# Stick-breaking values as the stationary operand, with 256 moving columns of turned weights

### Which function is being tuned?

```python
def block_bounds():
    bounds = [(0, N_META)]                       # N_META = 16
    for s in range(0, SEQ, BLOCK_Q):             # SEQ = 1024, BLOCK_Q = 128
        bounds.append((N_META + s, N_META + min(SEQ, s + BLOCK_Q)))
    return bounds

def stick_breaking_block(qb, kb, vb, start, end):
    z = jnp.einsum('bhqd,bhkd->bhqk', qb[:, :, start:end], kb[:, :, :end]).astype(jnp.float32)
    z = z / math.sqrt(HEAD_DIM)                  # HEAD_DIM = 64, 16 heads
    strict = jnp.arange(end)[None, :] < jnp.arange(start, end)[:, None]
    log_1m = jnp.where(strict, jax.nn.log_sigmoid(-z), 0.0)
    rcum = lax.cumsum(log_1m, axis=3, reverse=True)
    excl = jnp.concatenate([rcum[..., 1:], jnp.zeros_like(rcum[..., :1])], axis=-1)
    log_a = jax.nn.log_sigmoid(z) + excl
    a = jnp.where(strict, jnp.exp(log_a), 0.0)
    return jnp.einsum('bhqk,bhkd->bhqd', a.astype(vb.dtype), vb[:, :, :end])

# reference(), its one layer: h is the 16 meta tokens and x, 1040 rows of 1024
hn = rmsnorm(h, norm_mix_g[layer])
proj = hn @ w_in[layer]
qa, ka, va, qb, kb, vb, ga, gb = jnp.split(proj, split_idx, axis=-1)
...
for (s0, e0) in bounds:
    outs_a.append(diff_attn_block(qa, ka, va, lam, s0, e0))
    outs_b.append(stick_breaking_block(qb, kb, vb, s0, e0))
oa = jnp.concatenate(outs_a, axis=2)
ob = jnp.concatenate(outs_b, axis=2)
oa = rmsnorm(oa, subln_g[layer]) * (1.0 - lam_init)
oa = oa.transpose(0, 2, 1, 3).reshape(B, L, D_DIFF)
ob = ob.transpose(0, 2, 1, 3).reshape(B, L, D_SB)
ua = oa @ w_out_a[layer]
ub = ob @ w_out_b[layer]
merged = jax.nn.sigmoid(ga) * ua + jax.nn.sigmoid(gb) * ub
h = h + merged @ w_out[layer]
hm = rmsnorm(h, norm_mlp_g[layer])
h = h + jnp.square(jax.nn.relu(hm @ w_up[layer])) @ w_down[layer]
...
return rmsnorm(h, norm_final_g)[:, N_META:]
```

### What does the change do?

For the stick-breaking heads the operands of the product with the values swap places. Before, a 128-column tile of turned weights is stationary (low, then high) and 128 columns of one head's values (64 high, 64 low) move. After, those 128 value columns are stationary, and the low and high tiles of turned weights move together as 256 columns. The result is transposed: partitions 0 to 63 are the head's channels from the high values, 64 to 127 from the low ones, with two column halves for the two parts of the weights. Both heads now use the same 256 columns of PSUM. VectorE folds the two column halves (fold_b), ScalarE copies the lower 64 partitions to the upper place (shift_b), VectorE adds the two (sum_b), and the rows lie in the array outs as the finish stage wants them, so that its transposes of them go. Head A's product is as before.

```diff
-        v = s.sb("v", [P, KEY_TILES, 2, 2, P], F32R)
+        v = s.sb("v", [P, KEY_TILES, 4, 2, HD], F32R)
-        at_hi, at_lo = s.sb("at_hi", [P, 2, TILE_GROUP * P], F32R), s.sb("at_lo", [P, 2, TILE_GROUP * P], F32R)
+        at = s.sb("at", [P, 2, 2, TILE_GROUP * P], F32R)
...
-        def b_sums(x):
-
-            return ps[:, O_BANK, 2 * P:4 * P].rearrange("p (h x c) -> p h x c", h=2, x=2)[:, :, x, :]
+        def head_a(x):
+
+            return ps[:, O_BANK, 0:2 * P].rearrange("p (h x c) -> p h x c", h=2, x=2)[:, :, x, :]
+
+        def fold_place(h):
+
+            return junk[:, (2 * h) * P:(2 * h + 1) * P], junk[0:HD, (2 * h + 1) * P:(2 * h + 2) * P]
 
@@ -506,16 +511,18 @@
                     if what == "A" and g == 0:
                         if u:
                             pe.wait_ge(o_summed, u)
+                    if what != "A" and g == 0 and (u or what == "B1"):
+                        pe.wait_ge(b_folded, 2 * u + int(what[1]))
                     for x in range(TILE_GROUP):
-                        t = g * TILE_GROUP + x
+                        t, q = g * TILE_GROUP + x, slice(x * P, (x + 1) * P)
                         if what == "A":
-                            out, val = ps[:, O_BANK, 0:2 * P], v[:, t, 0, :, :].rearrange("p x c -> p (x c)")
+                            out, val = ps[:, O_BANK, 0:2 * P], v[:, t, 0:2, :, :].rearrange("p h x c -> p (h x c)")
+                            pe.matmul(out, at[:, ring, 1, q], val, start=(t == 0), stop=False)
+                            mm = pe.matmul(out, at[:, ring, 0, q], val, start=False, stop=(t == KEY_TILES - 1))
                         else:
-                            h = int(what[1])
-                            out = ps[:, O_BANK, (2 + h) * P:(3 + h) * P].rearrange("p (x c) -> p x c", c=HD)
-                            val = v[:, t, 1, :, h * HD:(h + 1) * HD]
-                        pe.matmul(out, at_lo[:, ring, x * P:(x + 1) * P], val, start=(t == 0), stop=False)
-                        mm = pe.matmul(out, at_hi[:, ring, x * P:(x + 1) * P], val, start=False, stop=(t == KEY_TILES - 1))
+                            out = ps[:, O_BANK, 2 * P:4 * P].rearrange("p (x c) -> p x c", x=2)
+                            val = v[:, t, 2 + int(what[1]), :, :].rearrange("p x c -> p (x c)")
+                            mm = pe.matmul(out, val, at[:, ring, :, q], start=(t == 0), stop=(t == KEY_TILES - 1))
                     mm.then_inc(valued, 1)
...
-                    act.activation(v[0:m, t, :, 0, :], ps[0:m, product_no(u, P_V + t) % 3, 0:2 * P].rearrange("p (b c) -> p b c", c=P),
+                    act.activation(v[0:m, t, :, 0, :], ps[0:m, product_no(u, P_V + t) % 3, 0:2 * P].rearrange("p (b c) -> p b c", c=HD),
...
-                    act.activation(at_hi[:, no % 2, :], ps[:, T_BANK, 0:TILE_GROUP * P], ACT.Copy).then_inc(t_hi_done, 1)
+                    act.activation(at[:, no % 2, 0, :], ps[:, T_BANK, 0:TILE_GROUP * P], ACT.Copy).then_inc(t_hi_done, 1)
...
+                def shift_b(u, h):
+                    whole, low = fold_place(h)
+                    act.wait_ge(b_folded, 2 * u + h + 1)
+                    if u:
+                        act.wait_ge(b_summed, 2 * (u - 1) + h + 1)
+                    act.activation(low, whole[HD:P, :], ACT.Copy).then_inc(b_shifted, 1)
+
                 def out_part(u):
 
-                    act.wait_ge(valued, 3 * GROUPS * (u + 1))
+                    act.wait_ge(b_folded, 2 * u + 2)
                     act.wait_ge(q_roped, min(u + 2, UNITS))
                     if u:
                         act.wait_ge(o_summed, u)
-                    act.activation(o_part[:, 0, :], ps[:, O_BANK, P:2 * P], ACT.Copy, scale=z_inv[:, 0:1])
-                    act.activation(o_part[:, 1, :].rearrange("p (h c) -> p h c", c=HD), b_sums(1), ACT.Copy).then_inc(o_parted, 1)
+                    act.activation(o_part[:, 0, :].rearrange("p (h c) -> p h c", c=HD), head_a(1), ACT.Copy, scale=z_inv[:, 0:1]).then_inc(o_parted, 1)
...
                     keys_a_high(u, 2)
                     keys_b_high(u, 1)
+                    shift_b(w, 0)
                     turned_high(w, "B1", 1)
                     keys_b_high(u, 2)
                     turned_high(w, "B1", 2)
@@ -774,6 +790,7 @@
                     values_high(u, 0)
                     values_high(u, 1)
                     out_part(w)
+                    shift_b(w, 1)
                     exp(u, 0)
                     values_high(u, 2)
...
-                    dve.tensor_tensor(at_lo[:, ring, :], ps[:, T_BANK, 0:TILE_GROUP * P], at_hi[:, ring, :], ALU.subtract).then_inc(t_lo_done, 1)
+                    dve.tensor_tensor(at[:, ring, 1, :], ps[:, T_BANK, 0:TILE_GROUP * P], at[:, ring, 0, :], ALU.subtract).then_inc(t_lo_done, 1)
...
-                    dve.scalar_tensor_tensor(out=outs[:, 0, u * P:(u + 1) * P], in0=ps[:, O_BANK, 0:P], scalar=z_inv[:, 0:1], in1=o_part[:, 0, :],
-                                             op0=ALU.mult, op1=ALU.add)
-                    dve.tensor_tensor(outs[:, 1, u * P:(u + 1) * P].rearrange("p (h c) -> p h c", c=HD), b_sums(0),
-                                      o_part[:, 1, :].rearrange("p (h c) -> p h c", c=HD), ALU.add).then_inc(o_summed, 1)
+                    dve.scalar_tensor_tensor(out=outs[:, 0, u * P:(u + 1) * P].rearrange("p (h c) -> p h c", c=HD), in0=head_a(0), scalar=z_inv[:, 0:1],
+                                             in1=o_part[:, 0, :].rearrange("p (h c) -> p h c", c=HD), op0=ALU.mult, op1=ALU.add).then_inc(o_summed, 1)
+
+                def fold_b(u, h):
+
+                    whole, _ = fold_place(h)
+                    dve.wait_ge(valued, VALUE_NO[u, f"B{h}", GROUPS - 1] + 1)
+                    if u:
+                        dve.wait_ge(b_shifted, 2 * (u - 1) + h + 1)
+                        dve.wait_ge(b_summed, 2 * (u - 1) + h + 1)
+                    dve.tensor_reduce(whole, ps[:, O_BANK, 2 * P:4 * P].rearrange("p (x c) -> p c x", x=2), AXX, ALU.add).then_inc(b_folded, 1)
+
+                def sum_b(u, h):
+                    whole, low = fold_place(h)
+                    dve.wait_ge(b_shifted, 2 * u + h + 1)
+                    dve.tensor_tensor(outs[h * HD:(h + 1) * HD, 1, u * P:(u + 1) * P], whole[0:HD, :], low, ALU.add).then_inc(b_summed, 1)
...
                     times_cos(u, 2)
                     keys_a_low(u, 1)
                     turned_low(w, "B1", 0)
+                    fold_b(w, 0)
                     add_sin(u, 2)
                     keys_b_low(u, 0)
                     keys_a_low(u, 2)
                     keys_b_low(u, 1)
+                    sum_b(w, 0)
                     turned_low(w, "B1", 1)
                     keys_b_low(u, 2)
                     turned_low(w, "B1", 2)
@@ -1047,7 +1086,9 @@
                     row_max(u, 0)
                     values_low(u, 0)
                     values_low(u, 1)
+                    fold_b(w, 1)
                     out_sum(w)
+                    sum_b(w, 1)
                     values_phase(u)
...
                 for n in range(N_SLOTS - FIRST_GATE):
+                    if n == 7:
+                        fold_b(w, 0)
                     for kind, what, group in GATE_ITEMS.get(n, []):
                         if kind == "turn":
                             turned_low(w, what, group)
                     if n == 0:
                         scan(w, "B1")
                     split(first + n + RING)
+                    if n == 8:
+                        sum_b(w, 0)
                     if n == LAST_VALUES:
+                        fold_b(w, 1)
                         out_sum(w)
+                    if n == LAST_VALUES + 1:
+                        sum_b(w, 1)
...
-    steps = turn_of("ob", 0) + turn_of("ob", 1) + halves("ub", 0) + turn_of("oa", 0) + turn_of("oa", 1) + halves("ub", 1) + halves("ua", 0)
+    steps = halves("ub", 0) + turn_of("oa", 0) + turn_of("oa", 1) + halves("ub", 1) + halves("ua", 0)
...
-                    if g == 0 or x == "dn":
+                    if x == "ub" and g == 0:
+                        pe.wait_ge(ob_lo_done, tiles + 1)
+                    elif g == 0 or x == "dn":
                         pe.wait_ge(lo_done, turn_no[rows, tiles] + 1)
...
+                def ob_high(g):
+                    act.activation(turned_rows("ob", g, 0), outs[:, 1, g * BANK:(g + 1) * BANK], ACT.Copy).then_inc(ob_hi_done, 1)
+
                 for g in range(2):
-                    high("ob", g)
+                    ob_high(g)
                     split(g)
...
+                def ob_low(g):
+                    dve.wait_ge(ob_hi_done, g + 1)
+                    dve.tensor_tensor(turned_rows("ob", g, 1), outs[:, 1, g * BANK:(g + 1) * BANK], turned_rows("ob", g, 0),
+                                      ALU.subtract).then_inc(ob_lo_done, 1)
+
                 for g in range(2):
-                    low("ob", g)
+                    ob_low(g)
                     split(g)
```

(16 more changed lines are left out.)

### What did one profiled run look like?

How to read it: one execution, slowest core, us unless ns; L and a number is a source line. 1 busy time by engine, 2 the same in 40 slices (tenths; PEclk the granted TensorE clock), 3 DMA queues, 4 the chain that set the end, 5 groups by cost and what they waited for, 6 DMA issues and landing times. The chain is left out here.

```text
span 740.4 us, 11722 instructions; the slowest of 8 cores (733.1 to 740.4 us)
## 1 busy us (share of the span) xinstructions
PE 693.8 (94%) x4712; PEld 650.7 (88%) x4712; DVE 503.1 (68%) x672; ACT 387.3 (52%) x585; POOL 104.7 (14%) x106
## 2 busy tenths in 40 slices
PE   3999889999999999999999999999999679699996
PEld 2999789999999999999999999999988557578884
DVE  3874796657656765765575576567577777589884
ACT  4653564544454454445345444534556755477772
POOL 1222121042014004101400420140020000000000
PEclk9999999999999999999999999999999798899999
DMA  8532421014002301400230140023049999999940
GB/s 247 193 116 64 151 71 58 31 38 135 29 1 80 121 1 42 131 30 1 77 124 1 38 135 29 2 77 96 6 167 289 335 327 339 322 296 337 341 168 29
DMA packets 23846, 93.91 MB, mean 127 GB/s; under 512 B 4576, under 2 KB 7648, under 8 KB 18160
## 3 DMA queue, kind: packets, MB, share of 16 engines
q1 hardware_dynamic: 23792, 93.17, 38.7%
HBM read 88.37 MB, written 0.52 MB: 120 GB/s over the span
## 5 line engine op out<-in xcount | busy, mean ns | idle before, releaser
L439 PE MATMUL banks<-w_lo,hn_hi 128*128 128x256 f32 (+1 forms) x576 | 163.9, 284 | 0.6 <-DVE w_lo L818 0.5
L441 PE MATMUL banks<-w_hi,hn_hi 128*128 128x256 f32 (+1 forms) x576 | 162.3, 282 | 0.0
L440 PE MATMUL banks<-w_hi,hn_lo 128*128 128x256 f32 (+1 forms) x576 | 162.1, 281 | 0.0
L425 PE MATMUL banks<-hn_hi,w_lo 128*128 128x344 f32 (+1 forms) x384 | 125.7, 327 | 1.2 <-DVE w_lo L818 1.2
L426 PE MATMUL banks<-hn_lo,w_hi 128*128 128x344 f32 (+1 forms) x384 | 123.3, 321 | 0.0
L427 PE MATMUL banks<-hn_hi,w_hi 128*128 128x344 f32 (+1 forms) x384 | 122.8, 320 | 0.0
L1342 DVE TENSOR_TENSOR f_lo<-wide_slots,f_hi 128x2048 fp32r<-128x2048 f32 x44 | 100.5, 2291 | 21.0 <-ACT f_hi L1284 20.5
L439 PEld LDWEIGHTS banks<-w_lo,hn_hi 128*128 128x128 f32 (+1 forms) x576 | 102.5, 178 | 2.6 <-issue 0.9
L440 PEld LDWEIGHTS banks<-w_hi,hn_lo 128*128 128x128 f32 (+1 forms) x576 | 102.6, 178 | 1.7
L441 PEld LDWEIGHTS banks<-w_hi,hn_hi 128*128 128x128 f32 (+1 forms) x576 | 102.6, 178 | 1.5
L1284 ACT ACTIVATE f_hi<-wide_slots 128x2048 fp32r<-128x2048 f32 x44 | 84.0, 1911 | 25.0 <-PE banks L1267 19.1
(11 more groups left out here) (164 smaller groups left out, 1345.6 us busy)
## 6 DMA issues: line engine op xcount, KB each, us to landing
wide_slots<-in_w_rows SPq DMA_DIRECT2D x44, 1024.0 KB, 12.7
w_raw<-in_w_units SPq DMA_DIRECT2D x58, 512.0 KB, 5.1
rope<-rope SPq DMA_DIRECT2D x64, 43.0 KB, 1.9
att<-in_x SPq DMA_DIRECT2D x4, 512.0 KB, 12.8
rope<-in_w_units SPq DMA_DIRECT2D x3, 512.0 KB, 5.3
mask<-in_w_units SPq DMA_DIRECT2D x3, 512.0 KB, 4.6
rope<-rope SPq DMA_DIRECT2D x32, 44.0 KB, 1.9
outs<-in_x SPq DMA_DIRECT2D x2, 512.0 KB, 14.4
```

What stands on the lines that cost most here:

```text
L425: pe.matmul(out, lo(slot, k, P), x_hi, start=(k == 0), stop=False)
L439: pe.matmul(out, x_hi, lo(slot, k % 4, 2 * P), start=(k == 0), stop=False)
L440: pe.matmul(out, x_lo, hi(slot, k % 4, 2 * P), start=False, stop=False)
L441: mm = pe.matmul(out, x_hi, hi(slot, k % 4, 2 * P), start=False, stop=(k == KT - 1))
```

### What were the times without the change?

| what | value |
|---|---|
| time, median of 3 runs | 740.88 us (740.63 to 751.15) |
| profiled execution, its own time | 742.21 us |
| span of its slowest core (8 cores: 733.1 to 740.4) | 740.4 us |
| PE busy | 693.8 us, 94%, 4712 matmuls |
| PEld (weight loads) busy | 650.7 us, 88% |
| DVE busy | 503.1 us, 68% |
| ACT busy | 387.3 us, 52% |
| POOL busy | 104.7 us, 14% |
| HBM read | 88.37 MB |

### Did it help?

Run time went down by 0.57%.

| | before | after |
|---|---|---|
| time, median of 6 runs each | 740.89 us | 737.02 us |
| span of the slowest core, profiled execution | 740.4 us | 735.8 us |
| median span of the 8 cores, profiled execution | 737.0 / 737.3 us (cores 0-3 / 4-7) | 732.0 / 731.9 us |
| PE busy, matmuls | 693.8 us, 4712 | 680.7 us, 4560 |
| PEld busy | 650.7 us | 634.4 us |

The ratio of the times is 0.9943, 95% interval [0.9925, 0.9961]: about 4 us faster. The forecast was 732 us with a range of 725 to 738: the time lies inside the range, but the gain is 4 us where 9 were forecast.

The account below looks back on a forecast made before the run. The prediction took TensorE to bound the kernel through the eight units. From 741 us it took 8.5 us (7 in the units, 1 among the gates, 0.5 in the finish), giving 732 us, range 725 to 738 us.

Parts of the forecast that it names:

- The price of a group: TensorE, stick-breaking groups: six matmuls at 0.67 us become three at 0.36 us; 48 groups save 15 us, 13 in the units.
- What the units keep: Eight units: after longer waits and the fold, about 1 us of 1.9 stays saved per unit, 7 us in all.
- the chain of key work: Units, head B1's first group: key copies, swaps and subtractions on other engines turn about 0.6 us saved per unit into waiting.
- twice 0.2 to 0.3 us for the fold: Units: B1's first product waits for the 256-column fold, 0.2 to 0.3 us showing, about as much again at B1's next group.
- Gates and finish: After the units: 1 us saved among the gates, 0.5 us in the finish, where eight transposes go.
- the weight transfer on the way to the end: Finish: first product can start about 1 us earlier, but the chain then stands on a 22 us weight transfer; 0.5 us counted.
- The way to the other side: Units: fold, shift and sum, at most about 1.2 us each, delay TensorE whole while the saving is swallowed: 745 us.

### Why the forecast of 732 us was off

**The outcome and its cause.** The change took the kernel from 740.89 to 737.02 us, a ratio of 0.9943 [0.9925, 0.9961]. It freed about 13 us of TensorE time in the eight units, and TensorE gave about 8 us of it back by waiting for VectorE at the transposes of head B1's weights ("turns"): the waits of its weight loads there grew from 2.6 us (5 waits) to 10.4 us (14 waits) on core 4, and from 2.6 to 10.3 us as the median of the 8 cores. Most of them are at the turn of B1's second group, and the rest at its third and first. The number that shows it: with the turns of B1's second and third group and the products behind them put half a projection item later, in TensorE's order alone, the waits at the turns fell to 1.3 us (2.1 on core 4), the first gate product came 9 us sooner, and the median span of the full-clock cores (those with a mean granted clock of at least 0.975) fell from 733.1 to 721.9 us. The same order in the kernel before gave only 1.6 us (736.4 to 734.8). At the later order the swap of the operands is worth 12.9 us, at the order that the change kept it is worth 4.

**The price of a group: right.** The forecast took 0.67 us for six matmuls of 128 columns and 0.36 us for three of 256, 13 us in the units and 2 us among the gates. The trace after the change has 0.32 us less for a group, and the units ended 12.0 us sooner once the waits were out of the way. In the trace each of these matmuls has a weight load of its own, and the starts are 0.11 us apart at 128 moving columns and 0.12 us at 256, so half the columns had saved almost nothing. The Trainium skill, page "TensorE: Matmul & The Clock Gate", section "LDWEIGHTS (loading the stationary operand)", gives a load its columns divided by 1.2 in nanoseconds, which makes an estimate of 107 ns for 128. The 0.11 us of the trace agree with it; that the loads set this pace is a reading, as no run changed them alone.

**What the units keep: the step that failed.** The forecast said that about 1 us of 1.9 would be left in a unit, 7 us in all; 4.9 us were there at the first gate product (542.6 to 537.7 us, median of 8 cores). Part of this lies in the forecast's own sum: it took off 0.6 us for the saving that the chain of key work swallows and twice 0.2 to 0.3 us for the fold, which leaves 0.7 to 0.9 us a unit, 5 to 6 us and not 7. The rest lies in the sizes; the mechanism was the one named. By medians of the 8 cores, over the six units that give something back:

- B1's second turn, behind the key work: the waits grew from 2.3 to 6.9 us, 0.77 us a unit where 0.6 was forecast.
- B1's third turn, behind fold and sum: 0 to 2.3 us, 0.38 us a unit where 0.2 to 0.3 was forecast.
- B1's first product, behind the fold: it started 0.42 us behind the start of its turn, and 0.30 us without the fold, so 0.12 us a unit where 0.2 to 0.3 was forecast.
- B1's first turn, which waits for the low part of B0's third group: 0.4 to 1.2 us, 0.14 us a unit, which the forecast did not have.

That is 1.4 us a unit where 1.0 to 1.2 was forecast, 8.5 us in all, and of the 13.4 us that the 42 groups in the units free, at 0.32 us each, it leaves the 4.9 us.

What holds the second turn is not the fold: without fold, shift and sum for head B0 (and so without its result) the waits there stayed at 6.9 us, while those at the third turn vanished. That kernel reached its first gate product 3.4 us sooner than the same units with the fold on the same chip, and its median full-clock core took 729.6 us, 3.5 us less. So the new steps for head B0 cost about 3 us. For the rest the trace shows what the second turn's low part stands behind on VectorE: a product with the cosines that waits for a swap by DMA, and a key subtraction. No run shortened that chain itself.

**Gates and finish: counted, and worth nothing.** The forecast counted 1 us among the gates and 0.5 us in the finish. The gates gave 2.15 us and the finish began 7.6 us earlier than before, but the last matmul came only 5.0 us earlier, which is the lead at the end of the units. The forecast named the weight transfer on the way to the end and did not draw the conclusion: from 560 to 600 us the DMA engines are busy 98 to 100%, and ScalarE waits for the ninth slot of weights, 5.3 us after where it was 2.2 us before (medians of 8 cores). With the first finish product held back by 5.9 us, by 40 extra transposes ahead of it, the transfer of the ninth slot was issued 6.7 us later and landed only 1.1 us later, at most 1.4 us of the delay was left at the end, and the median full-clock core took 732.6 us, where the changed kernel has 733.1. The page "HBM Reference" of the Trainium skill, section "Specifications (TRN2)", gives a core about 358 GB/s when both cores of a pair stream. The trace comes near it, with 337 GB/s from 577 to 600 us.

The leads of 4.9 and 5.0 us are those of the two profiled executions, whose own times lie 4.7 us apart; the medians of all executions differ by 3.9 us.

**The way to the other side did not happen.** It had the added steps, at most 1.2 us a unit, on top of a saving that the chain swallows whole, and gave 745 us; 1.2 us in each of seven units would be 8 us and 749. The steps cost VectorE a fold of 0.42 us and a sum of 0.28 us for each head and ScalarE a shift of 0.31 us for each, in place of one instruction of 0.28 us on each engine in a unit. Of this about 0.5 us a unit reached TensorE, all of it from head B0's steps, and with what the chain took it stayed below the 1.9 us that a unit had freed.

### What carries over to other kernels?

When the engine that bounds a stage gets faster, look at each place where it met another engine just in time, and move the meeting along with the saving: here moving two turns by half an item was worth two to three times what the change alone gave. A wait of some tenths of a microsecond at the same place in most units, in an engine that is otherwise 100% busy, marks such a place; before the change B1's second turn had 2.3 us of them in six units. And a lead that is won behind the start of a saturated transfer, here the gates' and the finish's, is lost at the next slot that has to land. That the chain that ended last runs through a transfer does not mean that an earlier issue lands it as much earlier.

### What was not expected of the hardware?

Nothing in the durations: the fold of 256 PSUM columns to 128 took 0.42 us, as long as a subtraction over 256 PSUM columns, and three swapped matmuls kept the pace of the projections (0.12 us at 256 moving columns). Unexpected was the schedule's room: an engine that showed 2.6 us of waits in the units could still gain 12.9 us from the same edit, if its order was moved by half an item.
